# Batched projection and norm stages, and fixed PSUM banks, in an eight-core encoder layer

## The diff under test

Four things are changed. The first stage's transposes use banks 4 and 5, the Fourier projection of each tile follows its own transposes into banks 0 to 3, and the combinations of a group follow directly. The nine query/key units of a head pair are recorded as three batches of three: all projections, all squares, all ones-matmuls, all Ln/Exp, all multiplies. The 16 memory units become four batches of four, one per head, recorded one head ahead of the attention that uses them; half of the softmax denominators are inverted by VectorE's reciprocal where ScalarE did Ln and Exp. The copy of the transposed neighbourhood output goes from ScalarE to VectorE.

```diff
-        def tok_norm_b(xi, gcol, dst_fn, dstB):
-            p, pB = next_ps()
+        def tok_norm_b(xi, gcol, dst_fn, dstB, bank=None):
+            p, pB = next_ps() if bank is None else (ps[bank], Bps[bank])
...
+        def proj_norm_batch(items):
+            P = []
+            for it in items:
+                p, pB = next_ps()
+                proj_fm(it["w"], it["wB"], slice(0, 128), it["rhs_fn"], it["rhsBs"], p, pB, 512)
+                P.append((p, pB))
+            SQ = []
+            for it, (p, pB) in zip(items, P):
+                sq, sqB = next_tb()
+                S.op("act", lambda e, sq=sq, p=p: e.activation(out=sq[:], in_=p[:], func=AF.Square), reads=[pB], writes=[sqB])
+                SQ.append((sq, sqB))
+            P2 = []
+            for it, (sq, sqB) in zip(items, SQ):
+                p2, p2B = next_ps()
+                S.op("pe", lambda e, p2=p2, sq=sq, it=it: e.matmul(p2[:], lhsT=it["mat"], rhs=sq[:], start=True, stop=True),
+                     reads=[sqB, Bcst], writes=[p2B])
+                P2.append((p2, p2B))
+            T = []
+            for it, (p2, p2B) in zip(items, P2):
+                t, tB = next_tf()
+                S.op("act", lambda e, t=t, p2=p2, it=it: e.activation(out=t[:], in_=p2[:], func=AF.Ln, scale=it["inv_d"], bias=EPS),
+                     reads=[p2B], writes=[tB])
+                S.op("act", lambda e, t=t: e.activation(out=t[:], in_=t[:], func=AF.Exp, scale=-0.5), reads=[tB], writes=[tB])
+                T.append((t, tB))
+            for it, (p, pB), (t, tB) in zip(items, P, T):
...
+                    S.op("dve", lambda e, it=it, p=p, t=t: e.scalar_tensor_tensor(out=it["out"], in0=p[:], scalar=it["gain"], in1=t[:],
...
         emitN(0)
         for i in range(8):
+            U = [(ps[e4], Bps[e4]) for e4 in range(4)]
             for e4 in range(4):
                 n = 4 * i + e4
+                lt = order[n]
                 if n + 1 < 32:
                     emitN(n + 1)
-                emitT(n)
-            if Upend:
-                emit_combos(*Upend.pop(0))
-            U = []
-            for e4 in range(4):
-                lt = 8 * e4 + i
-                p, pB = next_ps()
+                emitT(n, bank=4 + n % 2)
+                p, pB = U[e4]
                 hv = hT_tile(lt)
                 for k in range(8):
                     S.op("pe", lambda e, k=k, p=p, hv=hv: e.matmul(p[:], lhsT=hv[:, k, :], rhs=wu[:, k, :], start=(k == 0), stop=(k == 7)),
                          reads=[BhT[lt], Bwu], writes=[pB], inc=(k == 7))
-                U.append((p, pB))
-            Upend.append((i, U))
-        while Upend:
-            emit_combos(*Upend.pop(0))
+            if stop >= 2:
+                emit_combos(i, U)
...
+            proj_norm_batch(kitems[0:3])
+            proj_norm_batch(kitems[3:5] + qitems[0:1])
+            proj_norm_batch(qitems[1:4])
...
-                S.op("act", lambda e: e.activation(out=oT[:, hp, tl * 128:(tl + 1) * 128], in_=ptb, func=AF.Copy), reads=[poB], writes=[BoT[hp][tl]])
+                S.op("dve", lambda e: e.tensor_copy(out=oT[:, hp, tl * 128:(tl + 1) * 128], in_=ptb), reads=[poB], writes=[BoT[hp][tl]])
...
+        def emitDPN(h):
+            wmq, BwmqB = wsl[h % 4], Bwsl[h % 4]
+            S.dma("pool", wmq, wview(w_in)[:, :, 2048 + h * 128:2048 + (h + 1) * 128], writes=[BwmqB])
...
+            proj_norm_batch(items)
...
-            S.op("act", lambda e, t=t, pq=pq: e.activation(out=t[:], in_=pq[:], func=AF.Ln), reads=[pqB], writes=[tB])
-            S.op("act", lambda e, t=t: e.activation(out=t[:], in_=t[:], func=AF.Exp, scale=-1.0), reads=[tB], writes=[tB])
+            if tb % 2 == 0:
+                S.op("act", lambda e: e.activation(out=t[:], in_=pq[:], func=AF.Ln), reads=[pqB], writes=[tB])
+                S.op("act", lambda e: e.activation(out=t[:], in_=t[:], func=AF.Exp, scale=-1.0), reads=[tB], writes=[tB])
+            else:
+                S.op("dve", lambda e: e.reciprocal(out=t[:], in_=pq[:]), reads=[pqB], writes=[tB])
...
-        for i in range(len(dunits) + 1):
-            if i < len(dunits):
-                emitDproj(i)
-            if i >= 1:
-                emitDattn(i - 1)
+        emitDPN(0)
+        for h in range(4):
+            if h + 1 < 4:
+                emitDPN(h + 1)
+            for tb in range(4):
+                emitDattn(h, tb)
```

More of the change, by code:

```diff
@@ L364, in proj_fm @@
                      reads=[wB] + list(rhsBs), writes=[pB], inc=(k == 7))
+        def proj_norm_batch(items):
+            n = len(items)
+            P = []
[22 more added lines that the diff above has]
+            for it, (p, pB), (t, tB) in zip(items, P, T):
+                if it.get("split") is None:
+                    S.op("dve", lambda e, it=it, p=p, t=t: e.scalar_tensor_tensor(out=it["out"], in0=p[:], scalar=it["gain"], in1=t[:],
+                                                                                  op0=ALU.mult, op1=ALU.mult),
+                         reads=[pB, tB, it["gainB"]], writes=[it["outB"]])
+                else:
+                    for (pr, oap) in it["split"]:
+                        i0 = p[pr, :].rearrange("p (t q) -> p t q", q=128)
+                        i1 = t[pr, :].rearrange("p (t q) -> p t q", q=128)
+                        S.op("dve", lambda e, it=it, pr=pr, oap=oap, i0=i0, i1=i1: e.scalar_tensor_tensor(
+                            out=oap, in0=i0, scalar=it["gain"][pr], in1=i1, op0=ALU.mult, op1=ALU.mult),
+                            reads=[pB, tB, it["gainB"]], writes=[it["outB"]])
         dbg_off = [0]
@@ L432, in emitN, with emitT @@
             pend[n] = tok_norm_a(xt[xi][:], [Bxt[xi]])
-        def emitT(n):
+        def emitT(n, bank=None):
             lt = order[n]
-            tok_norm_b(pend.pop(n), V_G1, hT_tile(lt), BhT[lt])
+            tok_norm_b(pend.pop(n), V_G1, hT_tile(lt), BhT[lt], bank=bank)
         Upend = []
@@ L459, in build @@
         for i in range(8):
+            U = [(ps[e4], Bps[e4]) for e4 in range(4)]
             for e4 in range(4):
                 n = 4 * i + e4
+                lt = order[n]
                 if n + 1 < 32:
                     emitN(n + 1)
-                emitT(n)
-            if stop < 2:
-                continue
-            if Upend:
-                emit_combos(*Upend.pop(0))
-            U = []
-            for e4 in range(4):
-                lt = 8 * e4 + i
-                p, pB = next_ps()
+                emitT(n, bank=4 + n % 2)
+                if stop < 2:
+                    continue
+                p, pB = U[e4]
                 hv = hT_tile(lt)
@@ L570, in build @@
             S.dma("pool", nab.rearrange("p c h q -> p (c h) q"), nab_d[hp], writes=[Bnab])
+            qitems = []
             for tb in range(4):
[L572 to L576, removed]
-            for fb in range(5):
[L578 to L581, removed]
+                qitems.append(dict(w=wq, wB=BwqB, rhs_fn=(lambda k, tb=tb: hTf[:, k, 256 + tb * 512:256 + (tb + 1) * 512]),
+                                   rhsBs=BhTf[2 + 4 * tb:6 + 4 * tb], mat=blk64, inv_d=1.0 / 64, gain=vec2[:, 0:1], gainB=Bvec2, outB=BqT[tb],
+                                   split=[(H0, qzz[H0, 4 * tb:4 * tb + 4, 0, :]), (H1, qzz[H1, 4 * tb:4 * tb + 4, 1, :])]))
+            kitems = []
+            for fb in range(5):
+                kitems.append(dict(w=wk, wB=BwkB, rhs_fn=(lambda k, fb=fb: hTf[:, k, fb * 512:(fb + 1) * 512]),
+                                   rhsBs=BhTf[4 * fb:4 * fb + 4], mat=blk64, inv_d=1.0 / 64, gain=vec[:, V_KG:V_KG + 1], gainB=Bvec,
+                                   out=kT[:, fb * 512:(fb + 1) * 512], outB=BkT[fb]))
+            proj_norm_batch(kitems[0:3])
+            proj_norm_batch(kitems[3:5] + qitems[0:1])
+            proj_norm_batch(qitems[1:4])
             def emitS(tl):
@@ L645, in build, with emitDattn @@
             return nc
[L647 to L653, removed]
-            wmq, BwmqB = wsl[h % 4], Bwsl[h % 4]
[L655 to L664, removed]
+        mqs = [[reg(C_OFF + (hs * 4 + tb) * 512, 512) for tb in range(4)] for hs in range(2)]
+        Bmqs = [[Buf("mq%d_%d" % (hs, tb)) for tb in range(4)] for hs in range(2)]
+        S.claim([b for r in Bmqs for b in r], BVa + BqT + BkT)
+        def emitDPN(h):
+            wmq, BwmqB = wsl[h % 4], Bwsl[h % 4]
+            S.dma("pool", wmq, wview(w_in)[:, :, 2048 + h * 128:2048 + (h + 1) * 128], writes=[BwmqB])
+            items = []
+            for tb in range(4):
+                items.append(dict(w=wmq, wB=BwmqB, rhs_fn=(lambda k, tb=tb: hTf[:, k, 256 + tb * 512:256 + (tb + 1) * 512]),
+                                  rhsBs=BhTf[2 + 4 * tb:6 + 4 * tb], mat=ones, inv_d=1.0 / 128, gain=vec2[:, 1:2], gainB=Bvec2,
+                                  out=mqs[h % 2][tb], outB=Bmqs[h % 2][tb]))
+            proj_norm_batch(items)
+        def emitDattn(h, tb):
+            mq, mqB = mqs[h % 2][tb], Bmqs[h % 2][tb]
```

(30 more changed lines are left out.)

## The program it belongs to

```python
h = rmsnorm(x, norm1_g)                                   # 1024 wide
z = h @ w_in                                              # na q,k,v | f_u | m_q | 3 gates
y_na = neighbourhood_attention_2d(rmsnorm(q), rmsnorm(k), v, na_rpb) @ w_na_o
y_f = fourier_mix(f_u) @ w_f                              # Re FFT2, positions and channels
y_mem = memory_cross_attention(rmsnorm(m_q), rmsnorm(km), vm) @ w_mem_o
merged = sig(g0) * y_na + sig(g1) * y_f + sig(g2) * y_mem
x = x + merged @ w_out
x = x + jnp.square(relu(rmsnorm(x, norm2_g) @ w_ff1)) @ w_ff2
```

## Where the time went without the edit

| | |
|---|---|
| time, median of 3 runs | 1541.82 us (1539.86 to 1595.51) |
| profiled execution, its own time | 1549.95 us |
| its span on the slowest core | 1548.4 us (cores 1515.3 to 1548.4) |
| TensorE (PE) busy | 1306.1 us, 84% |
| ScalarE (ACT) busy | 614.1 us, 40% |
| VectorE (DVE) busy | 527.6 us, 34% |
| chain that ended last | PE 78%, ACT 7%, DMA 7%, issue 4%, DVE 3% |

### Its profile

How to read it: one execution, slowest core, us unless ns; L and a number is a source line. 1 busy time by engine, 2 the same in 40 slices (tenths; PEclk the granted TensorE clock), 3 DMA queues, 4 the chain that set the end, 5 groups by cost and what they waited for, 6 DMA issues and landing times.

```text
span 1548.4 us, 19640 instructions; the slowest of 8 cores (1515.3 to 1548.4 us)
## 1 busy us (share of the span) xinstructions
PE 1306.1 (84%) x6792; PEld 615.5 (40%) x6792; DVE 527.6 (34%) x850; ACT 614.1 (40%) x1082; POOL 97.8 (6%) x105
## 2 busy tenths in 40 slices
PE   2566799977787786656999999688699999999998
PEld 1233344424454452222444444233244444444444
DVE  1465500002323321221343434256152253255235
ACT  2433253336676785563222222122414423522531
POOL 0022210010000000002111110000000000000000
PEclk9776788979999998988999999899899999999999
DMA  7334541050403400015222241323623131221105
GB/s 141 120 112 120 166 109 55 0 73 2 61 7 55 67 9 0 0 28 55 28 28 28 28 42 14 55 83 108 109 32 51 28 55 28 32 51 28 28 1 218
DMA packets 74161, 87.19 MB, mean 56 GB/s; under 512 B 47568, under 2 KB 57936, under 8 KB 73040
## 3 DMA queue, kind: packets, MB, share of 16 engines
q0 software_dynamic: 63696, 42.73, 20.1%
q1 hardware_dynamic: 10368, 43.19, 8.6%
HBM read 120.26 MB, written 8.39 MB: 83 GB/s over the span
## 4 chain that ended last, share of the span: by engine, by line
PE 78%; ACT 7%; DMA 7%; issue 4%; DVE 3%; POOL 0%; ACTq 0%; DVEq 0%; POOLq 0%; SPq 0%
PE ps L843 14%; PE ps L854 14%; PE ps L740 11%; PE ps L363 7%; PE ps L513 6%; PE ps L475 5%; PE ps L752 4%; PE ps L554 2%; ACT tmpb L338 2%; PE ps L595 2%; PE ps L592 2%; PE ps L746 2%; PE ps L614 2%; PE ps L758 2%; DMA xt<-xr 2%
## 5 line engine op out<-in xcount | busy, mean ns | idle before, releaser
L857 DVE TENSOR_TENSOR arena<-ps,arena 128x512 f32<-128x512 f32 x256 | 176.7, 692 | 275.0 <-PE ps L854 240.5
L843 PE MATMUL ps<-arena 128*128 128x512 bf16 x1024 | 224.1, 381 | 8.2 <-DMA arena<-w_ff 8.2
L854 PE MATMUL ps<-arena 128*128 128x512 bf16 x1024 | 222.3, 379 | 0.0
L740 PE MATMUL ps<-arena 128*128 128x512 bf16 x768 | 183.3, 382 | 11.4 <-DMA arena<-w_mem_o 11.4
L847 ACT ACTIVATE tmpf<-ps 128x512 f32<-128x512 f32 x128 | 76.4, 597 | 259.3 <-PE ps L843 259.3
L843 PEld LDWEIGHTS ps<-arena 128*128 128x128 bf16 x1024 | 100.5, 98 | 130.4 <-issue 10.8
L762 ACT ACTIVATE tmpf<-ps,vec 128x512 f32<-128x512 f32 x96 | 66.0, 687 | 208.1 <-PE ps L740 208.1
L854 PEld LDWEIGHTS ps<-arena 128*128 128x128 bf16 x1024 | 100.2, 98 | 120.8
L363 PE MATMUL ps<-arena 128*128 128x512 bf16 (+1 forms) x448 | 118.6, 415 | 17.5 <-DMA arena<-w_mem_kv 9.8
L740 PEld LDWEIGHTS ps<-arena 128*128 128x128 bf16 x768 | 75.5, 98 | 103.5 <-issue 14.2
L602 ACT ACTIVATE PT<-ps 128x512 bf16<-128x512 f32 (+1 forms) x192 | 102.6, 537 | 16.5 <-PE ps L595 5.2
(11 more groups left out here) (89 smaller groups left out, 1206.5 us busy)
## 6 DMA issues: line engine op xcount, KB each, us to landing
xt<-xr SPq DMA_DIRECT2D x48, 512.0 KB, 3.8
arena<-w_ff POOLq DMA_DIRECT2D x16, 1024.0 KB, 8.4
arena<-w_in POOLq DMA_DIRECT2D x36, 256.0 KB, 6.1
arena<-fftab SPq DMA_DIRECT2D x4, 2048.0 KB, 11.4
y<-arena SPq DMA_DIRECT2D x16, 512.0 KB, 2.8
arena<-nabias POOLq DMA_DIRECT2D x4, 1728.0 KB, 13.5
arena<-w_mem_kv POOLq DMA_DIRECT2D x1, 2048.0 KB, 25.6
arena<-w_in POOLq DMA_DIRECT2D x2, 1024.0 KB, 20.0
```

The lines of the kernel that those rows point to most:

```text
L740: S.op("pe", lambda e, pg=pg, gw=gw, br=br, k=k, tb=tb: e.matmul(pg[:], lhsT=gw[:, br, k, :], rhs=hTf[:, k, 256 + tb * 512:256 + (tb + 1) ...
L843: S.op("pe", lambda e, p=p, k=k, fc=fc, tb=tb, s=s: e.matmul(p[:], lhsT=w1s[s][:, k, fc * 128:(fc + 1) * 128], rhs=h2T[:, k, tb * 512:(tb ...
L854: S.op("pe", lambda e, p=p, fc=fc, t=t, hf=hf, s=s, aT=aT: e.matmul(p[:], lhsT=aT[:, fc, t * 128:(t + 1) * 128], rhs=w2s[s][:, fc, hf * 51 ...
L857: S.op("dve", lambda e, p=p, t=t, hf=hf: e.tensor_tensor(out=x1[:, t, hf * 512:(hf + 1) * 512], in0=p[:], in1=x1[:, t, hf * 512:(hf + 1) * ...
```

## Expected

The prediction took the kernel as a row of stages with different limits, four of them touched. Its terms, 24 + 9 + 5 + 8 + 3 = 49 us off 1541.8, gave 1493 us, range 1465 to 1525.

## Measured

Faster: a run takes 1.6% less time than it did.

Beside the kernel before, the changed kernel took 0.9844 of its time (95% interval 0.9794 to 0.9893): 1509 to 1521 us against 1525 to 1547 us. On a second occasion, with the kernel before at 1525 to 1529 us, the ratio was 0.9899 (0.9882 to 0.9915), about 15 us (1 - 0.9899, times 1526). Every ratio and range here leaves out executions in which the cores of a die ran at a lower clock than the others. The forecast was 1493 us, 49 us less than before; the change gave a third to a half of that. The time itself lies within the stated range of 1465 to 1525 us.

The account below looks back on a forecast made before the run.

Parts of the forecast that it names:

- each projection now follows its own transposes through a VectorE multiply. I count 3 us gained.: First norm with the Fourier projection: bank conflict with the combinations goes, projections follow their own transposes; 3 us gained.
- The strongest way to the other side: First stage: finer interleave keeps TensorE at low clock, adding 35 us, batches give half; about 1550 us; slower 0.07.
- Batches of the query/key projection: Query/key projection: in batches of three only the last square is waited for; 36 x 0.65 = 24 us gained.
- the copy: Neighbourhood attention: transposed-output copy moves from full ScalarE to VectorE, which has room; 64 x 0.15 = 9 us gained.
- Memory attention: Memory attention, 105 us: batching removes waits on squares, but Ln/Exp pairs, held banks and serial units limit it; 5 us.
- the load of w_f: After memory attention: last projection ends one attention block earlier, so the 8.16 us load disappears behind it; 8 us gained.

## Review

### Why the prediction was wrong on the size

**Main cause.** The change makes two stages about 37 us faster and the first stage (norm, transposes and Fourier projection of all tokens) 20 us slower, and the forecast had counted that stage as a gain of 3. In means over the cores, with the kernel before at full clock: time to the end of the first stage 181.5 to 201.6 us, neighbourhood attention with its projections 250.8 to 229.7, memory attention 113.3 to 97.8, all the rest 3 us longer, together 13.5 us; the measured ratio of 0.9899 is 15 us. The first stage's part is shown from both sides. The new first stage alone, in the kernel before, took 1550.4 us, 1.4% longer; the changed kernel with the old first stage took 1500.0 us, 0.9818 of the kernel before.

**The step that failed: "each projection now follows its own transposes through a VectorE multiply. I count 3 us gained."** The dependence was seen and not priced. TensorE takes its work in the recorded order, so nothing fills the time between a tile's transposes and its projection: transposes of 0.61 us, the multiply of 1.22 and the projection of 1.89 stand one after another, and a tile takes 3.81 us. At a group's end VectorE does the two remaining combinations, 0.69 and 0.68 us, and the next tile's scaling, 1.18 us, ahead of the multiply; TensorE waits 3.77 us and runs the next projection at the low clock level in 3.57 us instead of 1.89. The Trainium skill, "TensorE: Matmul & The Clock Gate", under "Architectural detail: the array is 16× 32×32, not 1× 128×128", states that VectorE is a strict first-in, first-out engine; the trace agrees, the multiply starting at 146.01 us although its transposes had ended by 143.7. In the old order the four projections of a group, a burst of 32 matmuls, followed the transposes of four tiles, and VectorE worked on other tiles meanwhile. The gain that was counted was there, since about 17 us for which the projections waited for their banks are gone, and so are 30 of the 68 us ahead of the transposes; but TensorE now waits 66 us ahead of the projections, and the two together went from 85 to 103 us in the mean over the cores. These 18 us are nearly all of the stage's 20. With the projection recorded one tile later (a group's combinations move along with it), TensorE's waits ahead of it fell from 64 to 10 us on the slowest core and the kernel took 1469.7 us, 0.9624 of the kernel before. The interleave was therefore not wrong as such; the missing distance of one tile was.

**The strongest way to the other side** (a finer interleave that leaves TensorE at the low clock level for most of the first stage, 35 us, and about 1550 us in all) was the right stage and the wrong mechanism. The stage lost 20 us while its granted clock was higher, 0.83 over the stage against 0.72 in the first profile of the kernel before and 0.78 in the second, each on its slowest core.

**Batches of the query/key projection and the copy: 24 and 9 us forecast, 21 measured for both.** Both mechanisms held: the waits for squares, those of the memory units among them, fell from 46 to 9 us, a projection stretch without a wait at its end went from 26.5 to 19.2 us (6 forecast for each, 7.3 found), and the attention tile from 1.82 to 1.66 us. Each wait was 0.83 us (46.4 us in 56 waits) and not about 1, which makes 20 us of the 24. What the forecast left out is the seam between the projections of a head pair and its attention. On one core the four projection stretches gained 19 us and the four attention stretches 1, where 9 were counted for the copy. The batch that comes last is three query units, each multiplied in two halves, 4.88 us on VectorE, and some of their banks are those of the first scores; TensorE waited up to 5.8 us there, 13 us in all instead of 4.8. With the queries recorded first and the keys last, this part of the kernel took 223.4 us instead of 229.7. That accounts for about half of the 12 us missing. For the other half the traces show what goes with it: the shorter waits, ScalarE's backlog of Ln and Exp ahead of the first exponentials, and matmuls at the low clock level after the waits. How it divides among these was not separated, and neither the batches nor the copy was run alone.

**Memory attention: 13 us forecast, 15.5 measured, and the agreement is luck.** 8 of the 13 us were for the load of w_f, the weight of the Fourier branch, 8.16 us on the chain that ended last. They were not there to gain: TensorE worked on the last memory units while the load ran, and waited 1.2 us for it in that execution and 0.5 to 2.8 us on the cores of the second profile. The gain is that of the batches, for which 5 us were counted: 13.4 us of waits for squares fell to about 1 and those for the exponentials from 27 to 19 us, against some 9 us of new waits for the multiplies of a batch; the matmuls themselves took 4 us less. These are means over the cores. The reciprocals of 3.36 us are mostly hidden; the last one is not, and TensorE waits 3.1 us for the multiply behind it after the first six matmuls on w_f, which is counted in the rest.

**The reference point.** The forecast was read from a profile in which part of the first stage and the Fourier sums had a granted clock of 0.81 on six of eight cores. At full clock the kernel before takes about 1526 us and not 1542. That makes the forecast time too high by some 16 us and hides part of the error in the gain: at equal clocks the forecast of 49 us stands against 15. That the time fell within the stated range is luck to this extent: 16 us lower, the range would have ended at 1509 us, and the changed kernel takes 1510 us or a little more.

**Left open.** The rest grew by about 3 us, as much as the wait behind the last reciprocal; no run without the reciprocals was made to show it. The loads of weights are waited for in the rest at three places whose lengths also differ from core to core.

### What to carry to other kernels

When a stage feeds a matmul with what the same engine has just transposed, record the next tile's transposes ahead of this tile's matmul; moving a producer next to its consumer in an in-order queue turns hidden time into waits, and one tile of distance was worth 41 us here. When units are put into batches, price the seam: the last batch's work on the slower engines, and the buffers that it still holds, stand ahead of the next stage, so the batch whose result is needed last and costs least belongs at the end; that order was worth 6 us in its stage here. Before a load that stands on the chain is counted as a gain, read how long the engine behind it stood still: 8.16 us on the chain were 1.2 us of waiting. Read the granted clock by stage in the reference profile before summing up, since a stage at 0.81 can look like 10 us of gain.

### What was not expected of the hardware

VectorE's reciprocal of a 128x512 bank takes nearly five times as long as a multiply of that size (0.69 us). The line's own view in the kernel after (min, median and max in ns):

```profile
L719 DVE RECIPROCAL tmpf<-ps x8: 3356/3358/3359, 583.9 to 651.8; 128x512 f32<-128x512 f32 x8
```

ScalarE's Ln and Exp, which it stands in for, take 0.60 and 0.63 us.

The granted clock showed a value besides 1.00 (2.4 GHz) and 0.5 (1.2 GHz): 0.81, in one execution of the kernel before, from within the first stage (82 to 132 us, by core) through part or all of the Fourier sums, on cores 0 to 5 and not on 6 and 7. The sums took 101.7 us instead of 84.1 on the cores that had it all through. Another profiled execution of the same kernel had it on no core. The Trainium skill, "TensorE: Matmul & The Clock Gate", under "Seeing it yourself", describes a peak-current limiter that takes a whole die to 13/16 once a third core of that die runs dense matmuls, depending on the data. The value agrees; the condition does not come out of these traces, since all eight cores run dense matmuls for some 435 us in the feed-forward at a granted clock of 1.00, and since two cores of a die were spared. What sets it off here, and whether it is that limiter, stays open.
